# Earlier places in GpSimd's program for two weight loads, and tiles 11 and 12 projected back to back between attention and the channel mixer

**Trace summary.** One profiled execution on the slowest core, in us unless ns is written; L12 is line 12 of the kernel. 1 busy time (PEld: TensorE's weight loads), 2 busy tenths in 40 slices (PEclk: granted clock), 3 DMA queues, 4 the chain that ended last, 5 costly groups with the idle time before them and its releaser, 6 DMA issues.

```text
span 1007.5 us, 18296 instructions; the slowest of 8 cores (991.5 to 1007.5 us)
## 1 busy us (share of the span) xinstructions
PE 897.3 (89%) x6519; PEld 448.9 (45%) x6519; DVE 333.6 (33%) x551; ACT 468.5 (47%) x639; POOL 185.1 (18%) x206
## 2 busy tenths in 40 slices
PE   1646988789999999999777979999999999999997
PEld 1223433456555555555433524444444444444443
DVE  1234666835333344454552311211112112111112
ACT  4046655879999999999532411111111111111111
POOL 3222321100000122332241311001333000000232
PEclk9967999989999999999998989999999999999999
DMA  8974810998001712221262398948432145530232
GB/s 170 159 192 136 184 54 12 153 186 189 2 2 30 137 68 85 85 73 55 85 137 52 93 157 129 168 61 128 124 126 105 34 72 83 84 43 1 84 115 95
DMA packets 55062, 99.37 MB, mean 99 GB/s; under 512 B 3376, under 2 KB 32560, under 8 KB 54848
## 3 DMA queue, kind: packets, MB, share of 16 engines
q0 software_dynamic: 37792, 46.47, 31.2%
q1 hardware_dynamic: 17184, 51.73, 15.5%
HBM read 125.58 MB, written 16.78 MB: 141 GB/s over the span
## 4 chain that ended last, share of the span: by engine, by line
PE 76%; DMA 14%; issue 3%; DVE 3%; ACT 2%; POOL 2%; DVEq 0%; POOLq 0%; ACTq 0%; SPq 0%
PE ps L785 15%; PE ps L767 14%; PE ps L772 14%; PE ps L556 12%; PE ps L712 6%; PE ps L451 5%; DMA wsh<-w_ada 5%; DMA wst<-w_up 4%; DMA wring<-w_ada 4%; PE ps L667 4%; ACT PT L898 1%; PE ps L740 1%; PE ps L601 1%; DMA ropet<-rope 1%; DVE p7t L1153 1%
## 5 line engine op out<-in xcount | busy, mean ns | idle before, releaser
L898 ACT ACTIVATE PT<-ps 128x1024 bf16<-128x1024 f32 x288 | 285.5, 1024 | 26.8 <-PE ps L556 16.0
L767 PE MATMUL ps<-h2T,wst 128*128 128x512 bf16 x704 | 169.7, 385 | 20.1 <-DMA wst<-w_up 18.5
L915 ACT ACTIVATE sg<-ps 128x512 f32<-128x512 f32 x88 | 52.6, 598 | 247.8 <-PE ps L767 247.8
L772 PE MATMUL ps<-h2T,wst 128*128 128x512 bf16 x704 | 167.0, 380 | 0.0
L556 PE MATMUL ps<-QT,KT 96*128 96x512 bf16 x512 | 152.7, 379 | 9.1 <-ACT PT L898 3.6
L785 PE MATMUL ps<-wd,act 128*128 128x512 bf16 x704 | 152.3, 379 | 2.3 <-DVE act L1240 2.3
L1240 DVE TENSOR_TENSOR act<-sg,ps 128x512 bf16<-128x512 f32 x88 | 60.5, 687 | 241.9 <-PE ps L772 239.2
L712 PEld LDWEIGHTS ps<-Vt,PT 128*128 128x128 bf16 x2304 | 108.2, 97 | 66.9 <-issue 2.4
L712 PE MATMUL ps<-Vt,PT 128*128 128x65 bf16 x2304 | 117.0, 193 | 1.1 <-ACT PT L898 0.7
L767 PEld LDWEIGHTS ps<-h2T,wst 128*128 128x128 bf16 x704 | 68.9, 99 | 104.0 <-issue 24.8
L785 PEld LDWEIGHTS ps<-wd,act 128*128 128x128 bf16 x704 | 68.8, 98 | 85.8 <-issue 3.2
(11 more groups left out here) (176 smaller groups left out, 745.9 us busy)
## 6 DMA issues: line engine op xcount, KB each, us to landing
wst<-w_gate POOLq DMA_DIRECT2D x10, 1024.0 KB, 11.2
wst<-w_up POOLq DMA_DIRECT2D x10, 1024.0 KB, 16.9
xst<-x SPq DMA_DIRECT2D x16, 512.0 KB, 9.4
wring<-w_ada POOLq DMA_DIRECT2D x4, 2048.0 KB, 30.0
p7x<-x SPq DMA_DIRECT2D x16, 512.0 KB, 4.4
x1s<-p7x SPq DMA_DIRECT2D x16, 512.0 KB, 2.9
p7x<-x1s SPq DMA_DIRECT2D x16, 512.0 KB, 4.1
out<-p7x SPq DMA_DIRECT2D x15, 512.0 KB, 2.9
```

The lines of the kernel that those rows point to most:

```text
L767: m = e.matmul(pb(6), lhsT=wst[k % 2][0][:, kc, fi * 128:(fi + 1) * 128], rhs=h2T[:, kc, tok:tok + 512], start=kc == 0, stop=kc == 7)
L772: m = e.matmul(pb(7), lhsT=wst[k % 2][1][:, kc, fi * 128:(fi + 1) * 128], rhs=h2T[:, kc, tok:tok + 512], start=kc == 0, stop=kc == 7)
L898: e.activation(out=PT[i % 3][:], in_=pb2((i % 2) * 2), func=AF.Exp).then_inc(a_exp, 1)
L915: e.activation(out=sg[n % 2][:], in_=pb(6), func=AF.Silu).then_inc(a_sg, 1)
```

**Starting point.**

| what | value |
|---|---|
| time, median of 3 | 1006.98 us (1006.2 to 1007.98) |
| the profiled execution: its time, its span | 1009.09 us, 1007.5 us (core 5) |
| spans of cores 0 to 7 | 992.4, 1005.1, 1005.1, 991.5, 999.6, 1007.5, 992.2, 1005.5 us |
| granted clock of the cores | 0.966 to 0.978 |
| TensorE busy | 897.3 us, 89% of the span |
| ScalarE busy | 468.5 us, 47%; of it 285.5 us in the 288 exponentials of attention |
| TensorE idle for `wst`, core 5 | 18.5 us in two waits |
| the longest of these waits on cores 1, 2, 7 | 10.4, 10.3, 10.2 us |
| the same on cores 0, 3, 6 | 8.3, 7.5, 7.8 us |
| ScalarE's longest idle time between two exponentials, core 5 | 5.0 us, at 199.9 us |
| eight gate matmuls of a set, 545 to 575 us, granted clock 1.00 | 1.89 us |
| DMA traffic, page's slice 151 to 176 us | 12 GB/s |
| the wait for `wring` at the first gate on cores 1, 2, 7 | 1.2, 0.6, 6.2 us |

**Computes.**

```python
mod = jax.nn.silu(c) @ w_ada[l] + b_ada[l]
sh_m, sc_m, gt_m, sh_f, sc_f, gt_f = jnp.split(mod[:, None, :], 6, axis=-1)
...
attn_l = mla_attention(qn_l, qr_l, k_nope, k_rope, v_all)
four_l = fourier_mix(u_f, w_fourier[l])
y_lat = jnp.concatenate([four_l, attn_l], axis=-1) @ w_out[l]
x = x + gt_m * rms_norm(y_lat, g_post_mix[l])
h2 = modulate(rms_norm(x, g_pre_ffn[l]), sh_f, sc_f)
x = x + gt_f * rms_norm(swiglu(h2, w_gate[l], w_up[l], w_down[l]), g_post_ffn[l])
```

**Modification.** Four things move. Chunk 4 of the modulation weights is issued at an earlier place in GpSimd's list, behind the key rotation of the last token block; its wait stays. GpSimd's loop over tiles, which stands ahead of the load of block 1, runs to tile 10 instead of 11 (`NYA` is 11, `ND` is 12), and tile 11's roots and residual come with the entries `s` and `x` of `SEQ`. In `SEQ`, tile 11's projection goes ahead of the last heads' transposes, and tile 12's from behind set 1 to ahead of set 0.

```diff
-    at = {0: [("s", 11), ("T", 4)], 1: [("T", 5), ("x", 11), ("y", 12), ("Y", 12)], 2: [...],
+    at = {0: [("s", 11), ("T", 4)], 1: [("T", 5), ("x", 11), ("Y", 12)], 2: [...],
...
-    q = [("T", 0), ("T", 1), ("T", 2), ("T", 3), ("a", 15), ("y", 11), ("k", 11)]
+    q = [("T", 0), ("T", 1), ("T", 2), ("T", 3), ("y", 11), ("a", 15), ("k", 11), ("y", 12)]
...
+            elif kind == "u" and ev[1:] == (4, 0):
+                e.wait_ge(p_t, 18)
+                load_ada(4, wring[0], l_wa[0])
...
         e.dma_start(out=csc[:], in_=csc_d).then_inc(l_csc, 16)
-        e.wait_ge(p_t, 18)
-        load_ada(4, wring[0], l_wa[0])
         e.wait_ge(p_u, 16)
         load_ada(3, wring[1], l_wa[1])
...
         e.wait_ge(p_s, 144)
         load_block(0)
         e.wait_ge(g_mhalf, 1)
-        for t in range(ND):
+        for t in range(NYA):
             yroot(t)
             residual(t)
             xroot(t)
         e.wait_ge(p_pv, NIT)
         load_block(1)
         for kind, n in SEQ:
-            if kind == "Y":
+            if kind in ("Y", "s"):
                 yroot(n)
                 residual(n)
-            elif kind == "X":
+            elif kind in ("X", "x"):
                 xroot(n)
```

More of the change, by code:

```diff
@@ L53, in sequence @@
     last = {k: max(n for n, x in enumerate(SETS) if x[0] == k) for k in range(12)}
-    at = {0: [("s", 11), ("T", 4)], 1: [("T", 5), ("x", 11), ("y", 12), ("Y", 12)], 2: [("T", 6), ("S", 11), ("X", 12), ("S", 12)],
+    at = {0: [("s", 11), ("T", 4)], 1: [("T", 5), ("x", 11), ("Y", 12)], 2: [("T", 6), ("S", 11), ("X", 12), ("S", 12)],
           3: [("T", 7), ("y", 13), ("Y", 13)], 4: [("T", 8), ("X", 13), ("S", 13)], 5: [("T", 9), ("y", 14), ("Y", 14)],
```

**Predicted.** ScalarE was taken to pace attention, and TensorE to stand for two weight loads that GpSimd issues late. The terms 4 + 11 + 1.5 + 2 - 2.5 gave 16 us off, so 991 us, range 984 to 999.

**Effect.** Run time went down by 1.5%.

The changed kernel takes 994.17 us (median of 4 executions, 991.03 to 1045.56) beside 1007.48 us for the kernel before. The ratio is 0.9853, interval 0.9811 to 0.9894: faster by 1.5%. (The execution at 1045.56 us was disturbed on one die; the ratio leaves it out, and without it the median is 992.76 us.) The profiled execution's time is 995.59 us, its span 994.1 us on core 4; the cores' spans go from 974.2 to 994.1 us.

The account below looks back on a forecast made before the run.

Parts of the forecast that it names:

- block 1's load leaves earlier: Behind attention: issue 18 us forward, landing at 516 before TensorE's need at about 523; 11 us and some 1.5 us back.
- The order of the projections: Behind attention: tile 11's projection fills a 2.25 us wait for att; tile 12's, now before the first gate set, costs 2 to 3.
- the gate chunk: Inside attention: first gate's weights load 15 us earlier; 4 to 6 us back on core 5, 2 or 3 where less waited.
- The wait for block 2: Behind attention: 7.3 us before block 2 stays, since its load hangs on set 11 as before.
- The feared case: Rope transfers held up, attention 8 us late, block 1's wait only moves to block 2: about 1012 us; slower given 0.04.

Follow-up runs that it names:

- the seam part alone: The changed kernel with the first gate chunk back at its old place; block 1 early and tiles 11 and 12 back to back stay: 996.73 us, ratio 0.9864.

**Why the prediction was right, and where its sum was off.**

Forecast was 991 us, 16 us faster, with a range of 984 to 999; measured is 994.2 us, 13.3 us less than the kernel before beside it. Direction, range and main cause were right; the terms of the sum were read from one core and did not hold one by one.

- **Main cause: block 1's load leaves earlier.** GpSimd issued the second block of gate/up weights only after taking tile 11 through its norm, and TensorE stood 7.5 to 11.2 us for it (9.3 us in the mean over the cores). Issued right after attention it lands 11 us before TensorE wants it on the slowest core, and the wait is gone on all eight cores. The kernel before with this load alone moved took 995.3 us (ratio 0.9845), as fast as the whole change (0.9853), and the stretch from the last exponential to the first down matmul fell from 201.3 to 192.8 us in the mean. The forecast of 11 us for the wait and 1.5 us for the slow matmuls behind it fits core 5, which it was read from: an 11.18 us wait, and 2.0 us lost in the 16 matmuls behind it (3.57 and 2.25 us for eight, 1.89 at full clock), at a granted clock of 0.50 up to 538.4 us. The mean wait was smaller.
- **The order of the projections, forecast as 2 us won (tile 11's projection fills a wait ahead of the head transposes) and 2 to 3 us lost (tile 12's comes earlier), shows no net worth.** With the old order and the early load the stretch is 192.8 us, with the new order and the early load 192.6 us; with the gate chunk moved as well it read 191.1 us, so a difference of 1.5 us would not be seen. The waits change their names: on the slowest cores 3.8 us for the tiles att and p7t with the old order, 4.3 us for h2T, sg and act with the new one, with 16 slow matmuls (5.30 us) behind the first of them in either order.
- **The wait for block 2 was forecast to stay as it was, 7.3 us on the core read.** In the mean over the cores it was 3.6 us and is 4.5 us now, 4.8 to 5.6 us in the three other runs with an early block 1. Reading one core missed that cores 0, 3 and 6 had little of it (0.7 to 1.7 us); they now have 4.6 to 6.4 us. On core 5 itself it fell to 3.4 us. In the mean it takes back some 1 to 2 us of the seam's gain.
- **The earlier load of the first gate's modulation weights (the gate chunk), 4 us in the sum (4 to 6 on core 5, 2 or 3 on others), came to about that in the mean, by an account that left a term out.** Over the eight cores attention was 3.1 us shorter (312.2 to 309.2), 3.9 us with the gate chunk alone moved. The waits for these weights and the next chunk did vanish (3.8 us of TensorE's time in the mean). What came in their place in part are stops of TensorE that wait for no semaphore: 1.8 us in the mean before, 3.9 us after (3.0 us with the gate chunk alone moved), most of them with slow matmuls behind them, at a granted clock of 0.50. With the load of `wout`, the output projection's weights, held until attention step 60 the stops fell to 1.8 us and attention to 306.1 us. The prediction took the removed wait as time won, and did not ask what the busy DMA engines would hold up next. In the time of the slowest core the gate chunk does not show on top of the seam: the ratio is 0.9853 with both and 0.9864 with the seam part alone, with intervals that overlap; alone it gave 0.9944.
- **That the sum came close is in part luck.** On core 5 of the two profiled executions, the core that the terms were read from, the stretch behind attention fell by 18.9 us (208.2 to 189.3) where 12 were forecast, and attention by 0.3 us (310.9 to 310.6) where 4 to 6 were. The cores of one trace differ by up to 9 us in attention (304.7 to 313.5 in the changed kernel), so one core in one execution sizes neither term.
- The feared case, early gate weights that hold up the rope transfers, did not come: attention starts at 174.9 us in the mean, 175.2 before.

Sum over the cores' means: 0.2 (start) + 3.1 (attention) + 10.2 (seam) = 13.5 us, against 16 forecast.

**What to carry to other kernels.**

A load stands behind everything that its issuing engine waits for; look for the compute that an in-order issuing engine does ahead of a load, and move the load to the first point where its buffer is free. Take the size of a wait from all cores, not from the slowest one, since the slowest core is the one where the wait was largest. And when a wait for a transfer is removed while the DMA engines stay busy (a share of 0.94 here from 201 to 222 us), see what else goes through them before counting the wait as won.

**What the runs showed of the hardware that was not expected.**

Early in attention TensorE stops for 1 to 3.4 us without any semaphore, at the same few points of its program: on six of the eight cores of the changed kernel the first stop comes between the first and second of the same eight matmuls (1.11 to 3.40 us), and on core 5 before it was 1.11 us there. A later stop over 1 us, in the stretch of the `wout` load, is on all eight cores (on one put down to a ScalarE exponential), and on two, at 210 us, when that load is held back.

The traces' DMA packets tell what the stops hang on. Beside the data queues the profile lists one, q8, of the kind "instruction", with 57 packets and 0.93 MB in the kernel before, 16 KB each. The stops come at three fixed matmuls of TensorE's program. Over the six traces (both kernels, three with a part of the change alone, one with `wout` held back) and their eight cores that makes 144 starts of these three matmuls. No start comes less than 1.0 us after the end of the last q8 packet before it. The 50 starts that follow a stop of over 1 us (45 put down to nothing, 5 to a ScalarE exponential) come 1.2 to 1.6 us after it, and where the packet had ended 1.7 us or more before, the stop is at most 0.3 us. So TensorE there stands for a late packet of its program. That the weight transfers make the packet late is shown as far as the load of `wout` held back goes (stops over 1 us after 210 us on two cores, all eight with it in its place); the first stop, which comes before `wout` is issued, was not tested.

The Trainium skill, "DMA: Bandwidth & Descriptors", section "Queues, rings and completion order", says that each DMA engine serves its queue rows in turn, a packet at a time, and that row 14 carries the runtime's own refills. The link between traffic and stops in these runs agrees with the first (3.9 to 1.8 us with `wout` held back); on the second, the packets that the stops follow are on the queue that the profile numbers 8, not on its q14.
